# Up projections: reordered first and last pair, and the gate multiply of 26 of 32 groups on GpSimd

## The edit

VectorE's program: in the first pair the sums of the second product set go between the two halves of `late`, and the token sums of the third go ahead of its weight sums. In the last pair the weight sums of the first two down-projection groups go behind the four calls of `second_half_of`. The gate multiplies of groups 4 to 31 leave the pair loop: GpSimd does those of groups 4 to 29, VectorE those of 30 and 31 after the loop as before; in the first pair VectorE still multiplies group 3.

```diff
-                def late(g):
+                def late(g, between=None):
...
                     tt(U[:, 2 * (g % 2), 2:2 + HALF], Q7T[g % 2], PS[:, (7 * g + 5) % 8, 0:HALF], sub).then_inc(s_ev, 1)
+                    if between:
+                        between()
                     dve.wait_ge(s_pr, PR0[l] + 7 * u + 7)
...
                     if s == DEEP[0]:
-                        late(g0 - 1)
-                        deep_sums(s, 1)
+                        late(g0 - 1, between=lambda: deep_sums(s, 1))
+                        deep_tokens(2)
                         deep_sums(s, 2)
                         deep_joins(s, 0)
-                        deep_tokens(2)
                         deep_weights(g1, ("s2",))
...
                     else:
                         convolved(g0 - 2)
                         deep_joins(s, 0)
-                        gated(g0 - 2)
                         tapped(g0 - 1, 0)
...
                     deep_joins(s, 2)
-                    gated(g0 - 1)
+                    if s == DEEP[0]:
+                        gated(g0 - 1)
                     deep_sums(s + 1, 0)
-                    deep_weights(g0 + 2, ("s2",))
+                    if s < DEEP[-1]:
+                        deep_weights(g0 + 2, ("s2",))
                     deep_joins(s, 3)
-                    deep_weights(g0 + 2, ("s4",))
+                    if s < DEEP[-1]:
+                        deep_weights(g0 + 2, ("s4",))
                     second_half_of(s, 0, "c22")
-                    deep_weights(g1 + 2, ("s2", "s4"))
+                    if s < DEEP[-1]:
+                        deep_weights(g1 + 2, ("s2", "s4"))
                     second_half_of(s, 1, "c22")
                     second_half_of(s, 0, "c12")
                     second_half_of(s, 1, "c12")
+                    if s == DEEP[-1]:
+                        deep_weights(g0 + 2, ("s2", "s4"))
+                        deep_weights(g1 + 2, ("s2", "s4"))
...
                 convolved(FU - 2)
+                dve.wait_ge(s_y, FU * (l + 1) - 2)
                 gated(FU - 2)
...
+                def gated(g):
+                    u = FU * l + g
+                    if l and g == 16:
+                        pool.wait_ge(s_gso, 48)
+                    pool.wait_ge(s_gel, u + 1)
+                    pool.wait_ge(s_y, u)
+                    ca, cg, y = CV[:, 2 * (g % 2), :], CV[:, 2 * (g % 2) + 1, :], YT[:, g, :]
+                    g_.tensor_tensor(y[:, 0:SEQ], ca[:, 0:SEQ], cg[:, 0:SEQ], ALU.mult)
+                    g_.tensor_tensor(y[:, SEQ:T].rearrange("p (b s) -> p b s", b=NB),
+                                     ca[:, 512:560].rearrange("p (b s) -> p b s", b=NB)[:, :, 2:6],
+                                     cg[:, 512:560].rearrange("p (b s) -> p b s", b=NB)[:, :, 2:6], ALU.mult).then_inc(s_y, 1)
+
                 for g in range(FU):
...
                         g_.tensor_copy(U[:, 2 * (g % 2) + ag, 514:562].rearrange("p (b s) -> p b s", b=NB)[:, :, 0:2],
                                        UB[:, n, :].rearrange("p (b r) -> p b r", b=NB)).then_inc(s_pad, 1)
+                    if (g - 2) // 2 in DEEP:
+                        gated(g - 2)
```

## What the kernel has to compute

```python
def conv_ffn(h, buf, w_up, conv_w, conv_b, w_down):
    T = h.shape[1]
    u = h @ w_up
    full = jnp.concatenate([buf.astype(u.dtype), u], axis=1)
    c = conv_b + sum(conv_w[j] * full[:, j:j + T] for j in range(CONV_W))
    y = jax.nn.gelu(c[..., :D_FF], approximate=True) * c[..., D_FF:]
    return y @ w_down, full[:, T:]
```

## The kernel as it stood

| what | before |
|---|---|
| median of 3 runs | 2056.76 us (2056.57 to 2059.61) |
| the profiled execution: its time / its span | 2055.54 / 2053.7 us |
| TensorE (PE) busy | 2003.9 us, 98% of the span |
| VectorE (DVE) busy | 1621.8 us, 79% |
| ScalarE (ACT) busy | 627.9 us, 31% |
| GpSimd (POOL) busy | 292.7 us, 14% |
| mean granted TensorE clock | 0.997 |
| chain that ended last | PE 89%, DVE 4%, ACT 2%, DMA 2% |

### Profiler output for the unedited kernel

How to read it: one execution, slowest core, us unless ns; L and a number is a source line. 1 busy time by engine, 2 the same in 40 slices (tenths; PEclk the granted TensorE clock), 3 DMA queues, 4 the chain that set the end, 5 groups by cost and what they waited for, 6 DMA issues and landing times.

```text
span 2053.7 us, 36507 instructions
## 1 busy us (share of the span) xinstructions
PE 2003.9 (98%) x13158; PEld 1680.4 (82%) x13158; DVE 1621.8 (79%) x4016; ACT 627.9 (31%) x1523; POOL 292.7 (14%) x583
## 2 busy tenths in 40 slices
PE   8999999998899999999999999999999999999998
PEld 7856777787789999997898775778889999988997
DVE  6457996777899999998686885664999999987675
ACT  3016886563322222231000320533322232220002
POOL 1002000000022222231000100420122232220001
PEclk9999999999999999999999999999999999999999
DMA  9228205994336766663355424243366666743544
GB/s 228 66 58 264 69 2 144 268 286 96 126 95 152 163 147 144 154 150 107 107 161 198 145 83 104 71 134 102 121 139 144 150 153 157 164 106 109 158 145 160
DMA packets 313220, 284.04 MB, mean 138 GB/s; under 512 B 44082, under 2 KB 294170, under 8 KB 312274
## 3 DMA queue, kind: packets, MB, share of 16 engines
q1 hardware_dynamic: 275426, 234.60, 39.9%
q0 software_dynamic: 37616, 47.12, 12.0%
HBM read 251.15 MB, written 24.16 MB: 134 GB/s over the span
## 4 chain that ended last, share of the span: by engine, by line
PE 89%; DVE 4%; SPq 2%; ACT 2%; DMA 2%; issue 1%; DVEq 0%; ACTq 0%
PE PS L3252 17%; PE PS L3298 17%; PE PS L3307 15%; PE PS L3477 6%; PE PS L1928 3%; PE PS L3024 2%; PE PS L1720 2%; PE PS L3003 2%; PE PS L1799 2%; PE PS L902 2%; PE PS L830 2%; PE PS L850 2%; PE PS L817 2%; PE PS L1672 2%; PE PS L3191 1%
## 5 line engine op out<-in xcount | busy, mean ns | idle before, releaser
L4453 DVE SCALAR_TENSOR_TENSOR arena<-arena,CW 128x560 f32<-128x560 f32 x256 | 192.4, 795 | 1.0 <-ACT arena L3776 1.0
L4988 POOL COPY arena<-arena 128x16 f32<-128x16 f32 x128 | 73.4, 692 | 393.6 <-DVE arena L4411 335.2
L3776 ACT ACTIVATE arena<-arena,CB,CW 128x560 f32<-128x560 f32 x128 | 102.0, 845 | 46.7 <-DVE arena L4440 44.2
L3307 PE MATMUL PS<-arena,ring 128*128 128x272 f32 x448 | 110.7, 401 | 5.7 <-DVE arena L4411 5.7
L3307 PE MATMUL PS<-arena 128*128 128x272 f32 x448 | 111.8, 392 | 0.0
L3307 PE MATMUL PS<-arena,CONST 128*128 128x272 f32 x448 | 111.8, 392 | 0.0
L3252 PE MATMUL PS<-arena,ring 128*128 128x272 f32 x448 | 111.3, 392 | 0.0
L3307 PEld LDWEIGHTS PS<-arena,ring 128*128 128x128 f32 x448 | 86.9, 195 | 25.2 <-DVE arena L4411 7.0
L3307 PEld LDWEIGHTS PS<-arena,CONST 128*128 128x128 f32 x448 | 85.1, 190 | 17.6
L3252 PEld LDWEIGHTS PS<-arena,ring 128*128 128x128 f32 x448 | 85.1, 190 | 17.5
L3298 PE MATMUL PS<-XT 128*128 128x136 f32 x672 | 96.1, 279 | 0.0
(11 more groups left out here) (709 smaller groups left out, 4911.4 us busy)
## 6 DMA issues: line engine op xcount, KB each, us to landing
ring<-in_w_ffn_up SPq DMA_DIRECT2D x64, 1024.0 KB, 8.4
ring<-in_w_ffn_down SPq DMA_DIRECT2D x32, 1024.0 KB, 5.2
ring<-in_w_ffn_down SPq DMA_DIRECT2D x80, 256.0 KB, 3.2
ring<-in_cache_nsa_kv SPq DMA_DIRECT2D x128, 128.0 KB, 6.2
arena<-in_cache_nsa_kv SPq DMA_DIRECT2D x56, 256.0 KB, 7.0
ring<-ring POOLq DMA_DIRECT2D x28, 512.0 KB, 6.7
ring<-in_w_ml_in SPq DMA_DIRECT2D x12, 1024.0 KB, 5.6
arena<-in_cache_nsa_win SPq DMA_DIRECT2D x16, 512.0 KB, 6.6
```

The lines of the kernel that those rows point to most:

```text
L3307: last = mm(dst, lhs[:, k, :], rhs(k), start=False, stop=(k == 3), skip_group_check=True)
L3776: nc.scalar.activation(CV[:, 2 * (g % 2) + ag, :], U[:, 2 * (g % 2) + ag, 2:562], ACT.Identity, bias=cb[:, l, n:n + 1], scale=cw[:, l, 2, ...
L4453: v.scalar_tensor_tensor(out=c, in0=U[:, 2 * (g % 2) + ag, tap:tap + 560], scalar=cw[:, l, tap, n:n + 1], in1=c, op0=ALU.mult, op1=ALU.add)\
L4988: g_.tensor_copy(ULS[:, n, :].rearrange("p (b r) -> p b r", b=NB), u[:, 514:562].rearrange("p (b s) -> p b s", b=NB)[:, :, 4:6])
```

## Measured

Slower: a run takes 1.6% more time than it did.

| what | before | after |
|---|---|---|
| median | 2058.19 us (2056.57 to 2060.04, 4 runs) | 2092.27 us (2089.4 to 2093.59, 4 runs) |
| span of the profiled execution | 2053.7 us | 2087.6 us |
| VectorE busy | 1621.8 us | 1661.0 us |
| GpSimd busy | 292.7 us | 370.6 us |

The changed kernel is slower: ratio 1.0164, 95% interval 1.0152 to 1.0177, about 34 us. "Before" is higher here than in the first table because a fourth run, of 2060.04 us, is added to the three counted there.

The account below looks back on a forecast made before the run. The prediction took TensorE, running without gaps in the middle pairs, as the bound. Only the ends of each layer's pairs would gain, 0.2 to 1.7 us a layer, 1.2 us taken for both, giving 2055.6 us, within 2052.8 to 2062.

Parts of the forecast that it names:

- Middle pairs have TensorE busy without gaps: Up projections in middle pairs: TensorE's groups follow each other, so VectorE work taken away there gains nothing.
- The middle pairs stay as they are: Middle pairs: GpSimd's 1.12 us multiply ahead of ScalarE's L3776 fits in about one microsecond of room; no change.
- The way to a slower kernel: 26 later pairs: multiplies stretched by VectorE's traffic use up the room, hold TensorE 0.5 us each; 2069 us.
- TensorE's wait of 0.47 us for a token sum in each layer's first pair goes: First pair: token sums put ahead remove TensorE's wait for the last of four, gaining 0.47 us a layer.
- In each layer's last pair 4.3 us are freed: Last pair: moved weight sums free 4.3 us; 3.1 us idle and 1.45 us stretched matmuls leave minus 0.25 us.
- 1.2 us of gain for both layers: Ends of each layer's run of pairs: 0.2 to 1.7 us a layer, 0.4 to 3.4 for two; 1.2 taken.

## Review

### Why the prediction was wrong

The kernel became 34 us slower because each gate multiply on GpSimd stops VectorE. A VectorE instruction with two operands in SBUF that meets the multiply stands until it has ended: a weight sum of 0.43 us took 2.55 us beside a multiply, a tap (a step of the convolution) of 0.80 us took 2.15. The runs show it: with the reordering alone the kernel took 2057.57 us, as before; with GpSimd multiplies added whose results no engine uses, 2122.62 us; with memsets of nearly the same total length in their place, 2057.07 us. By busy time, VectorE gave away 52 times 0.86 us (0.68 + 0.18), 45 us, and was still 39 us busier, so it stood about 84 us, 1.6 us for each gate multiply, close to the mean length of GpSimd's 128x512 instruction (1.59 us). In 24 pairs of groups the standing held TensorE up, by 1.26 us where it was read: about 30 of the 34 us.

Step by step:

- *Middle pairs have TensorE busy without gaps, so less VectorE work buys nothing.* The traces agree as far as they go: before, the middle pairs follow each other every 23.97 to 24.00 us without a wait of TensorE. No run took the 45 us off VectorE without giving GpSimd the multiplies.
- *The middle pairs stay as they are.* Wrong, and this is the step that failed. The multiply was weighed as a delay of ScalarE's first convolution step, with about one microsecond of room until TensorE's third product set. ScalarE did come about 0.8 us later after a pair's first product (1.34 against 0.50 us), but it did not come last: what it then copies for VectorE's joins (the additions of products for which the third set waits) was ready at 736.71, and the joins began at 739.55. VectorE came 2.09 us later (its taps, which stand ahead of the joins, 3.09 us after the pair's first product instead of 1.00). That VectorE's own instructions would stretch was not considered, and it had only about the same microsecond of room; its joins held TensorE 0.99 us in this pair, and the pair took 25.24 us instead of 23.98.
- *The way to a slower kernel: VectorE's traffic stretches GpSimd's multiplies, 0.5 us in each of 26 pairs, 2069 us.* The place was right and the count nearly, 24 pairs. The direction that set the price was not foreseen: the multiply stretches VectorE, by 2.1 us in the place that counts, and the pair read above lost 1.26 us. GpSimd's 128x512 multiply did take longer too, 1.59 us instead of 1.12, but the path through ScalarE did not hold TensorE.
- *TensorE's wait of 0.47 us for a token sum in each layer's first pair goes.* It did.
- *In each layer's last pair 4.3 us are freed, and 3.1 us of idle time and 1.45 us of slowed matmuls, both in the down projection, take them back.* The mechanism was right: in the kernel with the reordering alone the later product idled 3.54 us, and the two products after it took 2.9 us longer at a granted clock that fell from 1.00 to 0.50. So the slowed stretch was priced at half of what it took. The reordering was forecast at 1.2 us of gain for both layers and measured at 0.6 us, with an interval from 2.7 us of gain to 1.2 us of loss; so the closeness confirms no more than that the effect is small, and not even its sign.

The trace of before held the warning, in the second layer's mixer, where GpSimd already multiplies. Its timeline:

```profile
1293.13 1.04 POOL L2547 TENSOR_TENSOR ring<-ring,arena 128x512 f32<-128x512 f32 x1
...
1293.78 0.44 DVE L2443 TENSOR_TENSOR arena<-arena,PS 128x272 f32<-128x272 f32 x1 [0.79 <-PE PS L1799]
...
1299.17 1.04 POOL L2547 TENSOR_TENSOR ring<-ring,arena 128x512 f32<-128x512 f32 x1
1299.27 0.96 DVE L2337 TENSOR_TENSOR arena<-arena 128x8 f32<-128x8 f32 x1
...
1300.50 0.17 DVE L2324 TENSOR_TENSOR arena<-arena 128x8 f32<-128x8 f32 x1
```

An operation on eight columns, a maximum (L2337), takes 0.96 us beside the multiply and ends with it; in its other executions it takes 0.17 us, as one of the same size does just after (L2324). An addition with an operand in PSUM (PS) keeps its 0.44 us beside the multiply. The Trainium skill, page "SBUF — State Buffer", section "Who interferes with whom", states that a VectorE instruction with two SBUF inputs contends with a GpSimd instruction that reads SBUF, that the lock is held for the whole instruction, and that a GpSimd instruction which only writes does not contend. The traces agree: 0.96 us with two SBUF operands, 0.44 us with one in PSUM, and beside GpSimd's memsets the usual length, 0.42 us for a weight sum beside short ones and 1.28 us for a difference over 128x1088 beside one of 3.51 us.

What stays open: which of the two came first. The trace has the weight sum starting 0.45 us ahead of the multiply that stops it, but GpSimd's spans are rough.

### What to carry to other kernels

Before work goes to GpSimd, look in the trace at what VectorE does during any existing GpSimd instruction with SBUF inputs: moving a gate multiply of 0.86 us off VectorE cost VectorE 1.6 us of standing. Price such a move by the room that VectorE has where the multiply will fall, not by busy shares: with only the even groups' multiplies on GpSimd the kernel took 2061.49 us, about 3 us more than before, and the odd ones' cost the other 31. And a wait freed on TensorE is worth only what the next producer can follow: with the reordering alone, 4.3 us freed in a layer's last pair were used up by 3.54 us of waiting for VectorE's hidden sums and by matmuls that took 2.9 us longer at a fallen clock.

### What had not been expected of the hardware

Sixteen small GpSimd multiplies (128x34) in place of a long one (128x512 with its small second part) stretched VectorE's instructions by only 0.05 to 0.16 us each, where the long one held an instruction for 2.1 us; but GpSimd then needed 6.72 us for them. With the reordering alone, TensorE's granted clock read 0.50, that is the lower level of 1.2 GHz, in the 4 us that followed 3.54 us without work, and 0.73 in the 3 us behind, before it was 1.00 again.
